# A hybrid decoder block on eight cores: the order of the first projections, of the rotation's steps, and of late work on VectorE

### What is the reference?

```python
p = x @ W_in                                   # columns split into [q | k | v | B | C | h]
q, k = rope(q), rope(k)                        # [x1*cos - x2*sin, x2*cos + x1*sin], halves of 32 in a head of 64
attn = sliding_window_gqa(q, k, v, sinks)      # window 128, 16 query heads, 2 key/value heads
conv = B * causal_depthwise_conv3(C * h)
x = layer_norm(alpha * x + concat(attn, conv) @ W_out, ln1_g, ln1_b)
a, g = split(causal_depthwise_conv3(x @ W_up))
x = layer_norm(alpha * x + (silu(a) * g) @ W_down, ln2_g, ln2_b)
```

### What was edited?

In the first pass the first two of three v groups come before the third tile of x instead of after it. In each rotation VectorE now does both products from PSUM (cosine into `rt0`, sine into `rt1`), ScalarE swaps the halves of the sine product within SBUF, and GpSimd adds; the sign in the sine table moves accordingly, and `rt0` has three buffers. The three `bias` operations of the first pass now stand after the second, third and fourth rotations of the second pass. In the last pass `gain` of rows 1 to 5 stands after the first of the three groups of the next row instead of the second, from row 2 on.

```diff
--- before.py
+++ after.py
@@ -179,8 +179,7 @@
         hT += [view(base["H"] + 2 * T * i, BF16, [T]) for i in range(CQ - 4)]
         krot = view(base["H"], BF16, [XW])
         v = view(base["H"] + XW * 2, BF16, [NB + 2, 128])
-        swp = [view(base["H"] + 8192 + 2048 * i, F32, [512]) for i in range(2)]
-        rt0 = [view(base["H"] + 12288 + 2048 * i, F32, [512]) for i in range(2)]
+        rt0, rt1, swp = [[view(base["H"] + XW * 4 + 1552 * i, F32, [388]) for i in range(a, e)] for a, e in ((0, 3), (3, 5), (5, 7))]
         xb = [view(base["H"] + 4096 * i, BF16, [D]) for i in range(4)]
         xp = view(base["H"] + 8192, F32, [NB, NW])
         z = view(base["Z"], F32, [NB, D])
@@ -314,7 +313,8 @@
         def first_order(u):
 
             if u == 0:
-                head = [TOGETHER[w] + (t,) for t in range(NT) for w in range(len(TOGETHER))] + [("v", 0, t) for t in range(NT)]
+                side_by_side = [[group + (t,) for group in TOGETHER] for t in range(NT)]
+                head = side_by_side[0] + side_by_side[1] + [("v", 0, 0), ("v", 0, 1)] + side_by_side[2] + [("v", 0, 2)]
             else:
                 head = [(name, j, t) for t in range(NT) for name, j in (("k", 0), ("v", 0), ("q", 0))]
             return head + [("q", j, t) for j in range(1 if u else len(TOGETHER) - 1, 8) for t in range(NT)]
@@ -623,8 +623,8 @@
 
             for u in range(NU):
                 for no, (kind, j, t) in enumerate(first_order(u)):
-                    if u == 0 and no < NT * len(TOGETHER):
-                        if no % len(TOGETHER) == 0:
+                    if u == 0 and (kind, j) in TOGETHER:
+                        if kind == "k":
                             together(t)
                         continue
                     among = LOW if u and no < 4 else ALL
@@ -734,9 +734,9 @@
                 rope_no[0] += 1
                 if k >= 2:
                     act.wait_ge(rot.s, k - 1)
-                b = landed(act, (u,) + name)
+                act.wait_ge(rope_step.s, rope_step.at((u,) + name))
                 for d0, s0 in ((0, 32), (32, 0), (64, 96), (96, 64)):
-                    ins = act.activation(out=swp[k % 2][d0:d0 + 32, 0:n], in_=ps[s0:s0 + 32, b, 0:n], func=AF.Copy)
+                    ins = act.activation(out=swp[k % 2][d0:d0 + 32, 0:n], in_=rt1[k % 2][s0:s0 + 32, 0:n], func=AF.Copy)
                 ins.then_inc(swapped.s, swapped.up((u,) + name))
 
             def exps(u, s):
@@ -824,9 +824,9 @@
                 for d0 in (32, 64, 96):
                     act.activation(out=cosT[d0:d0 + 32, :], in_=cosT[0:32, :], func=AF.Copy)
                 act.wait_ge(tab_in[1].s, tab_in[1].at(u))
-                act.activation(out=sinT[0:32, :], in_=sinT[32:64, :], func=AF.Copy, scale=-1.0)
-                act.activation(out=sinT[64:96, :], in_=sinT[32:64, :], func=AF.Copy, scale=-1.0)
-                act.activation(out=sinT[96:128, :], in_=sinT[32:64, :], func=AF.Copy).then_inc(tab_ready.s, tab_ready.up(u))
+                act.activation(out=sinT[32:64, :], in_=sinT[0:32, :], func=AF.Copy, scale=-1.0)
+                act.activation(out=sinT[96:128, :], in_=sinT[0:32, :], func=AF.Copy, scale=-1.0)
+                act.activation(out=sinT[64:96, :], in_=sinT[0:32, :], func=AF.Copy).then_inc(tab_ready.s, tab_ready.up(u))
 
             act.wait_ge(const_in[3].s, 16)
             act.wait_ge(set_up.s, set_up.at("eps"))
@@ -932,13 +932,14 @@
                 k = rope_no[0]
                 rope_no[0] += 1
                 key = (u,) + name
+                if k >= 3:
+                    dve.wait_ge(rot.s, k - 2)
                 if k >= 2:
-                    dve.wait_ge(rot.s, k - 1)
-                dve.wait_ge(swapped.s, swapped.at(key))
-                b = banks.of(key)[0]
-                dve.tensor_tensor(out=rt0[k % 2][:, 0:n], in0=ps[:, b, 0:n], in1=cosT[:, t0:t0 + n], op=ALU.mult).then_inc(free[b], 1)
-                dve.tensor_tensor(out=swp[k % 2][:, 0:n], in0=swp[k % 2][:, 0:n], in1=sinT[:, t0:t0 + n], op=ALU.mult).then_inc(
+                    dve.wait_ge(swapped.s, k - 1)
+                b = landed(dve, key)
+                dve.tensor_tensor(out=rt1[k % 2][:, 0:n], in0=ps[:, b, 0:n], in1=sinT[:, t0:t0 + n], op=ALU.mult).then_inc(
                     rope_step.s, rope_step.up(key))
+                dve.tensor_tensor(out=rt0[k % 3][:, 0:n], in0=ps[:, b, 0:n], in1=cosT[:, t0:t0 + n], op=ALU.mult).then_inc(free[b], 1)
 
             def merged(u, s):
                 p, i = STEPS[u][s]
@@ -1065,11 +1066,15 @@
             dve.memset(lead, 0.0).then_inc(set_up.s, set_up.up("xzero"))
             for u in range(NU):
                 dve.wait_ge(tab_ready.s, tab_ready.at(u))
-                for kind, j, t in first_order(u):
+                waiting = biased(u - 1) if u else []
+                turned_in = [x for x in first_order(u) if x[0] != "v"]
+                for no, (kind, j, t) in enumerate(turned_in):
                     if kind == "k":
                         rope(u, ("k", t), KT[u][t][0], KT[u][t][1])
-                    elif kind == "q":
+                    else:
                         rope(u, ("q", j, t), QT[u][t][0], QT[u][t][1])
+                    if waiting and no:
+                        bias(u - 1, (u - 1, 2), waiting.pop(0))
                 if u == 0:
                     for i in (0, 1, 2, 3, 5):
                         dve.wait_ge(const_in[i].s, 16)
@@ -1191,12 +1196,10 @@
                                     gain(u, key, r - 1)
                                 if u + 1 == NU and r == NB - 2:
                                     gain(u, key, r)
-                            elif g == PAIRS[-2] and u + 1 == NU and 0 < r < NB - 1:
+                            elif g == (PAIRS[1] if r >= 2 else PAIRS[-2]) and u + 1 == NU and 0 < r < NB - 1:
                                 gain(u, key, r - 1)
                 if u + 1 < NU:
                     gain(u, key, NB - 1)
-                    for r in biased(u):
-                        bias(u, key, r)
                 else:
                     last_row(key, NB - 1)
 
@@ -1230,9 +1233,9 @@
                 rope_no[0] += 1
                 key = (u,) + name
                 feed(key)
-                pool.wait_ge(rope_step.s, rope_step.at(key))
+                pool.wait_ge(swapped.s, swapped.at(key))
                 taken(pool, key)
-                pool.tensor_tensor(out=dst, in0=rt0[k % 2][:, 0:n], in1=swp[k % 2][:, 0:n], op=ALU.add).then_inc(rot.s, rot.up(key))
+                pool.tensor_tensor(out=dst, in0=rt0[k % 3][:, 0:n], in1=swp[k % 2][:, 0:n], op=ALU.add).then_inc(rot.s, rot.up(key))
 
             def sink_shift(u, s):
                 p, i = STEPS[u][s]
@@ -1339,7 +1342,7 @@
                 if u:
                     sp.wait_ge(h_done.s, h_done.at((u - 1, FCH - 1)))
                 sp.dma_start(out=cosT[0:32, :], in_=cos_d[u]).then_inc(tab_in[0].s, tab_in[0].up(u))
-                sp.dma_start(out=sinT[32:64, :], in_=sin_d[u]).then_inc(tab_in[1].s, tab_in[1].up(u))
+                sp.dma_start(out=sinT[0:32, :], in_=sin_d[u]).then_inc(tab_in[1].s, tab_in[1].up(u))
                 if u == 0:
                     sp.dma_start(out=sinkp, in_=sink_d).then_inc(const_in[3].s, 16)
                     for i in range(4):
```

### Where does the old version spend its time?

One profiled execution on the slowest core, in us unless ns is written; L12 is line 12 of the kernel. 1 busy time (PEld: TensorE's weight loads), 2 busy tenths in 40 slices (PEclk: granted clock), 3 DMA queues, 4 the chain that ended last, 5 costly groups with the idle time before them and its releaser, 6 DMA issues.

```text
span 2673.1 us, 47960 instructions; the slowest of 8 cores (2667.0 to 2673.1 us)
## 1 busy us (share of the span) xinstructions
PE 2616.5 (98%) x17632; PEld 1632.8 (61%) x17632; DVE 1489.2 (56%) x1961; ACT 769.5 (29%) x1783; POOL 546.2 (20%) x607
## 2 busy tenths in 40 slices
PE   6999999999999999999999999999999999999997
PEld 4666765664665566466766668566556646645653
DVE  1577457973454354355465773778435535543556
ACT  4655203330220122022276550143112202201224
POOL 3444200420100110010154540024111001001004
PEclk9999999999999999999999999999999999999999
DMA  9755744544543642554885558263464245436543
GB/s 167 126 88 74 155 92 73 86 92 75 95 70 56 105 78 46 88 94 69 142 221 110 92 82 201 36 112 63 89 110 73 51 82 89 70 66 98 88 76 126
DMA packets 100644, 254.17 MB, mean 95 GB/s; under 512 B 42178, under 2 KB 46402, under 8 KB 95426
## 3 DMA queue, kind: packets, MB, share of 16 engines
q0 software_dynamic: 50832, 199.95, 45.4%
q1 hardware_dynamic: 49588, 51.17, 6.7%
HBM read 425.85 MB, written 16.78 MB: 166 GB/s over the span
## 4 chain that ended last, share of the span: by engine, by line
PE 92%; DVE 3%; DMA 2%; issue 2%; POOL 0%; ACT 0%; DVEq 0%; ACTq 0%; POOLq 0%
PE ps L532 46%; PE ps L724 17%; PE ps L554 13%; PE ps L690 8%; PE ps L714 5%; DMA arena<-x 1%; DMA arena<-w_up 1%; DVE arena L987 0%; PE ps L718 0%; PE ps L545 0%; DVE arena L958 0%; DVE ps L956 0%; DVE arena L960 0%; PE ps L645 0%; PE ps L609 0%
## 5 line engine op out<-in xcount | busy, mean ns | idle before, releaser
L532 PE MATMUL ps<-arena 128*128 128x342 bf16 x8448 | 1229.3, 307 | 0.9 <-DMA arena<-w_up 0.9
L532 PEld LDWEIGHTS ps<-arena 128*128 128x128 bf16 x8448 | 815.7, 97 | 413.1 <-issue 2.5
L816 ACT ACTIVATE arena<-ps 128x342 f32<-128x342 f32 x528 | 236.8, 454 | 1174.7 <-PE ps L532 1174.5
L724 PE MATMUL ps<-arena 128*128 128x512 bf16 (+1 forms) x2288 | 467.0, 367 | 0.0
L554 PE MATMUL ps<-arena 128*128 128x384 bf16 (+3 forms) x2976 | 440.9, 309 | 4.3 <-ACT arena L868 2.6
L1151 DVE TENSOR_SCALAR arena<-arena 128x1024 f32<-128x1024 f32 x176 | 132.3, 752 | 453.6 <-ACT arena L816 451.1
L554 PEld LDWEIGHTS ps<-arena 128*128 128x128 bf16 x2976 | 287.3, 98 | 147.4 <-issue 11.8
L724 PEld LDWEIGHTS ps<-arena 128*128 128x128 bf16 x2288 | 223.8, 98 | 241.8 <-issue 0.2
L1221 POOL DMA_DIRECT2D arena<-w_up x176 | 114.1, 653 | 923.8 <-PE ps L532 583.7
L690 PE MATMUL ps<-arena 128*128 128x256 bf16 (+3 forms) x1632 | 239.6, 308 | 2.2 <-DVE arena L1114 0.8
L1154 DVE SCALAR_TENSOR_TENSOR arena<-arena 128x1024 f32<-128x1024 f32 x176 | 226.1, 1285 | 18.7 <-DVE arena L1151 0.5
(11 more groups left out here) (94 smaller groups left out, 1541.5 us busy)
## 6 DMA issues: line engine op xcount, KB each, us to landing
arena<-w_up POOLq DMA_DIRECT2D x176, 512.0 KB, 7.5
arena<-w_down POOLq DMA_DIRECT2D x64, 704.0 KB, 8.5
arena<-w_in POOLq DMA_DIRECT2D x68, 512.0 KB, 9.8
arena<-w_out POOLq DMA_DIRECT2D x16, 1024.0 KB, 10.7
out<-arena SPq DMA_DIRECT2D x15, 1024.0 KB, 4.3
arena<-xtm SPq DMA_DIRECT2D x6, 2048.0 KB, 35.2
arena<-ln SPq DMA_DIRECT2D x8, 1024.0 KB, 11.4
arena<-x POOLq DMA_DIRECT2D x16, 384.0 KB, 25.1
```

The lines of the kernel that those rows point to most:

```text
L532: ins = pe.matmul(ps[:, b, 0:n], w[:, kc, :], src[:, kc, t0:t0 + n], start=(kc == 0), stop=(kc == KC - 1))
L724: ins = pe.matmul(bank_of(b, 128, g), hT[cq][:, r * 128:(r + 1) * 128], w[cq], start=(cq == 0), stop=(cq == CQ - 1))
L816: act.activation(out=ubuf[:, 2 * (ch % 2) + h, t0:t0 + n], in_=ps[:, b, 0:n], func=AF.Copy).then_inc(free[b], 1)
```

### How long did it take before?

| | before |
|---|---|
| time, median of 3 | 2674.81 us |
| the profiled execution's own time, and its span | 2674.75 us, 2673.1 us |
| TensorE busy | 2616.5 us (98%) |
| VectorE, ScalarE, GpSimd busy | 1489.2, 769.5, 546.2 us |
| share of TensorE in the chain that ended last | 92% |
| TensorE waits for x by DMA | 26.6 us, 2 times |
| ScalarE's swaps (L739), 32 x 384 and smaller | 97.0 us, 216 of them, 449 ns each |

### What was predicted before the run?

TensorE was taken as the bound, busy 2616.5 of 2673.1 us. Gains of 3.2 + 1.7 + 0.8 = 5.7 us, stated as 6 us, gave 2668.8 us, with a range of 2665.0 to 2672.5.

### What happened to the run time?

Run time stayed within half a per cent, down by 0.34%.

| | before | after |
|---|---|---|
| median of 20 runs | 2676.18 us | 2667.5 us |
| median of the undisturbed runs (11 and 14) | 2674.89 us | 2667.14 us |
| profiled span, slowest core | 2673.1 us | 2665.9 us |
| TensorE busy | 2616.5 us | 2614.7 us |

The ratio is 0.9966, with a 95% interval of 0.9953 to 0.9979: faster by 0.3%, or 7.75 us between the undisturbed medians.

What follows compares the result with a forecast made beforehand.

Steps and rivals of the forecast that it cites:

- the three priced parts: Start of the first pass, 3.2 us; between the two passes, 1.7 us; tail behind TensorE's last product, about 0.8 us.
- the term of the v groups: First pass, v blocks moved ahead of x's third tile: 2.2 us of gap and 1.0 us of clock, 3.2 us.
- The gap ahead of the third tile: First pass, TensorE's 3.48 us wait for x: v products fill it, 2.2 us won, 1.3 us of waiting may remain.
- The clock behind the gap: Third tile of x, granted clock 0.86: 64 products take 11.0 us at full clock, not 12.24; 1.0 us counted.
- The biases between the rotations: Between the two passes: with rotations ahead of three biases, TensorE's 1.75 us wait goes, 1.7 us won.
- The order of the rotation's steps: Rotations: banks released ahead of ScalarE's copies, but no wait inside the projections of q hangs on them; nothing counted.
- the rival that the new rotation makes the v move possible: Old rotation put back: banks needed by moved v groups free later, 2 us or more over the changed kernel; no chance given.
- The tail: Last pass, end: gain moves into VectorE's idle 0.89 us at 2648.69, giving about 0.8 us.
- The way to slower: Late v weights, low clock and banks held by the longer rotation chain with biases add about 2 us: 2677 us.

### Why was the prediction right, and where its terms were off?

The main cause of the gain is the move of two v groups ahead of the third tile of x. Made alone in the old kernel it took 4.3 us off (2674.55 to 2670.27 us), and taken out of the new one it cost 4.2 us (2671.32 against 2667.14 us), out of 7.75 us in all. The direction, the order of the three priced parts and the range (2665.0 to 2672.5 us) held. The predicted gain of 6 us was 1.75 us too small: the term of the v groups was too low, and one part that the traces price at about 1 us was counted as nothing. The range was wide enough to take in both, so that it held says little about these two terms.

- **The gap ahead of the third tile.** The prediction said that of 3.48 us of waiting for x, 2.2 us would be won, since the weights of v might land as late as 44.9 us. That bound was met on one core only (44.98 us, 1.41 us of waiting); on the other seven the wait was 0.00 to 0.75 us, where the old kernel's eight cores had waited 2.72 to 3.64 us. The bound was the worst case, and the sum took it as the likely one.
- **The clock behind the gap.** The prediction counted 1.0 us for the granted clock, 0.86 over the third tile. Right in kind, too small in size: it took 11.0 us (four times 2.76 us for 16 products) as the full-clock time of the tile's 64 products, but unbroken they take 10.56 us, so 1.7 us of 12.24 could return and not 1.2. With v moved they took 10.56 us on all cores, where six of eight had taken 12.1 us or more. With the gap filled instead with products that are thrown away, x no earlier and v no earlier, the clock stayed at 1.00 on all cores and the kernel took 1.3 us less. The timing alone can't exclude zero (ratio 0.9995, 0.9984 to 1.0005), but the trace shows the mechanism: the tile's products ran at 2.76 us for 16, with waits of 0.73 us for x between them on one core. So, as an estimate from these figures, between 1.3 and 1.7 us of the move's 4.3 us are the clock and the other 2.6 to 3.0 us the wait; the prediction had 1.0 and 2.2.
- **The biases between the rotations.** The prediction took the 1.75 us wait of TensorE, behind three `bias` operations of VectorE, as the gain: 1.7 us. The start of the second pass up to the end of its v became 1.9 us shorter on every core (21.10 to 19.19 us), since two groups that started 4.51 us apart now follow in 2.60 us. It is 19.19 us with the old rotation as well, so the place of the biases does it. With the biases put back ahead of the new rotations the kernel took 3.35 us more (2670.49 us), not 1.9: the wait was then 2.08 us, as the new rotation frees a bank one product later once VectorE gets to it, and the stretch 2.24 us longer on six cores. On the two others the clock fell behind the wait and it was 3.9 us longer, but the slowest core of the trace was not one of them, so 1.1 us of the 3.35 stay unexplained. The part is worth 1.9 us over the old kernel, and more where the new rotation is already in, so the costs of taking out each part alone (4.2, 3.35, 1.0 and 0.8 us) sum to more than the gain.
- **The order of the rotation's steps.** The prediction counted nothing, having looked for waits only inside the projections of q. There are none there, and the rival that the new rotation makes the v move possible fell too (40.39 us to q with the old rotation). But with the old rotation put back the kernel took 1.0 us more (2668.14 us). That difference is not clear of the scatter of the runs; the traces carry it: three waits of TensorE downstream of the projections, in the attention and in W_out's stage, were 1.1 us longer in sum, as they are in the old kernel. Counted from the start of q, VectorE then began the first pass's attention 1.0 us later (40.0 instead of 39.0 us). The step that failed is the one that ended the search at the end of the stage where the rotation stands. That these waits follow from the later start is an inference from the two traces, and the long stretches, in which they lie, are only 0.5 us shorter in the changed kernel than in the old one (medians of cores that differ by up to 3 us).
- **The tail.** 0.8 us were predicted from VectorE's idle 0.89 us ahead of a group of the last rows; with `gain` put back behind the second group the tail from TensorE's end on was 0.9 us longer (14.80 against 13.90 us, medians of eight cores), and the kernel took 0.8 us more. Right, though the two kernels' runs overlap and the trace alone decides.
- **The way to slower** (late weights of v, low clock, banks held by biases) did not happen: no core had its clock fall over the third tile, and no wait was added at the start of the second pass (0.6 us for VectorE stand there in both kernels).

The terms as read are 4.1 to 4.3 us for v, 1.9 for the biases, about 1.0 for the rotation and 0.9 for the tail, 7.9 to 8.1 us in sum against 7.75 us.

### What carries over to other kernels?

When the engine that bounds a kernel waits for a transfer, look in its own program for work whose inputs are already there and whose weights stand ahead in the same queue; here reordering cost nothing and bought 2.6 to 3.0 us of wait and 1.3 to 1.7 us of clock. Price such a wait by both: the idle time, and how much longer the next products take than the same products elsewhere. And when an engine off the path gets through a stage earlier, follow that to the first waits of the next stage before counting it as zero.

### What did the runs show of the hardware?

TensorE's granted clock fell after short waits, but not always after the same one. In the kernel before, waits of 2.77 us on core 0 and 3.48 us on core 4 were followed by slow products (12.1 and 12.24 us for 64), a wait of 2.86 us on core 2 was not. With the biases first, all cores waited about 2.08 us and the clock fell on two of eight. So the length of the wait does not decide by itself. As the time is that of the slowest core, a fall on a few cores can set it: with v put back behind the third tile, the three cores whose clock fell had the three longest spans. It need not do so: with the biases first, the slowest core was one without a fall. In 2 us windows of core 4 of the kernel before, in its wait and behind it:

```profile
45.00:47.00 2.00, 0.00 (x0) 0.00 (x0) 1.02 (x2) 1.49 (x4) 0.99 (x1) 1.00 1.05 151
47.00:49.00 2.00, 1.90 (x9) 1.00 (x10) 0.73 (x2) 1.62 (x5) 1.00 (x1) 0.70 1.03 149
49.00:51.00 2.00, 2.00 (x8) 0.99 (x7) 0.72 (x2) 1.45 (x3) 0.99 (x1) 0.50 1.05 184
51.00:53.00 2.00, 2.00 (x13) 1.13 (x12) 0.59 (x2) 0.00 (x0) 1.00 (x1) 0.95 1.09 202
53.00:55.00 2.00, 2.00 (x15) 1.22 (x13) 0.00 (x0) 0.00 (x0) 0.00 (x0) 1.00 1.12 161
```

On this core the clock is still 1.00 in the window that lies in the wait, falls to 0.50 once the products run again, and is back at 1.00 in the window from 53 us on; the window at 0.50 holds 8 products, the one at 1.00 holds 15. On core 0 of the same execution the mean over the wait itself was already 0.95. The Trainium skill, "TensorE: Matmul & The Clock Gate", section "Part 1: The HAM clock gate", gives two levels, 1.2 and 2.4 GHz; the trace agrees, with 0.50 and 1.00 as the steady values and others only in windows that hold a change.

The swap itself did not get cheaper by reading from SBUF instead of PSUM. ScalarE's copies of 32 x 384 float32 took 482 ns each from PSUM in the old rotation and 522 ns from SBUF in the new one (144 of each), 105.7 instead of 97.0 us for all 216 copies. No wait of TensorE for ScalarE is longer in the new kernel's trace.
